# Weight splits of w_a, w_r and w_o on ScalarE and VectorE instead of GpSimd, with another order of work where retention begins and ends

### What is the reference?

```python
def mixer_layer(x, conv_buf, s_prev, pos, g, w_in, conv_w, w_a, w_r, w_o, log_gamma):
    h = rmsnorm(x, g)
    hc, b, c, z_a, q, k, v, z_r, g_a, g_r = jnp.split(h @ w_in, split_at, axis=-1)
    # u = c * hc; conv = causal 3-tap convolution of u
    a = ((b * conv) * jax.nn.silu(z_a)) @ w_a
    # q, k turned by rotary, then per head (4) chunkwise:
    #   o = (q k^T * decay) v + (q s_prev) * q_dec;  s_new = gamma^L s_prev + (k * k_dec)^T v
    o = head_norm(o)
    r = (o * jax.nn.silu(z_r)) @ w_r
    merged = jax.nn.sigmoid(g_a) * a + jax.nn.sigmoid(g_r) * r
    return x + merged @ w_o
```

### What does the change do?

From the third unit of w_a of each layer to the last unit of w_o, `w_hi` is written by ScalarE (`split_high`) and `w_lo` by VectorE (`split_low`); GpSimd keeps the gate units, the first two units of w_a and the small powers. Where retention begins, ScalarE writes `K_hi` ahead of the high part of the fifth product tile, and both engines do the first value tile ahead of the last gate pair's `finish`. Behind the last head VectorE takes the mean and the normalisation of the last outputs ahead of other work.

```diff
@@ -642,6 +642,9 @@
                 u = l * NU + idx
                 s = u % 2
                 pool.wait_ge(raw_loaded[s], 16 * (u // 2 + 1))
+                if idx == U_G and l:
+
+                    pool.wait_ge(weights_split, u)
                 if idx in (U_A, U_A + 1):
                     pool.wait_ge(product_done, 7 * (l * NP + NP - 1) + (M2 if idx == U_A else M6) + 1)
                 elif u >= 2:
@@ -711,17 +714,9 @@
                 split(l, U_A + 1)
                 for h in range(HEADS):
                     hn = l * HEADS + h
-                    split(l, U_A + 2 * h + 2)
                     o_pow(hn, 0, DEC, 8, 1)
                     o_pow(hn, 1, P, 0, 4)
-                    if h < HEADS - 1:
-                        o_pow(hn, 2, P, 4, 4)
-                        split(l, U_A + 2 * h + 3)
-                    else:
-                        split(l, U_A + 2 * h + 3)
-                        o_pow(hn, 2, P, 4, 4)
-                for idx in range(U_R + 2, NU):
-                    split(l, idx)
+                    o_pow(hn, 2, P, 4, 4)
                 if l < LAYERS - 1:
                     split(l + 1, U_G)
             norm_rstd(LAYERS)
@@ -850,6 +845,15 @@
             def high_prod(l, k):
                 act.wait_ge(prod_loaded[k], 16 * (l + 1))
                 do(prod[k][0][:, :], prod[k][2][:, :], ACT.Copy).then_inc(prod_high, 1)
+
+            def split_high(l, idx):
+
+                u = l * NU + idx
+                s = u % 2
+                act.wait_ge(raw_loaded[s], 16 * (u // 2 + 1))
+                act.wait_ge(unit_done, u - 1)
+                act.wait_ge(weights_split, u)
+                do(w_hi[s][:, :], w_raw[s][:, :], ACT.Copy).then_inc(weights_hi, 1)
 
             def take_a(l, m):
 
@@ -945,8 +949,8 @@
                         high_w(l, n + 1, M7)
                         high_w(l, n + 1, M4)
                     else:
-                        for k in range(2, 5):
-                            high_prod(l, k)
+                        high_prod(l, 2)
+                        high_prod(l, 3)
 
                 for h in range(HEADS):
                     hn = l * HEADS + h
@@ -957,12 +961,14 @@
                     act.wait_ge(hc_loaded, 16 * (l + 1))
                     do(K_hi[:, :, :], by_chunk(sm_a), ACT.Identity, scale=hc[:, h, KDEC:KDEC + 1]).then_inc(k_high, 1)
                     if h == 0:
-                        for k in range(5, KT):
+                        for k in range(4, KT):
                             high_prod(l, k)
-                        finish(l, NP - 1)
                     act.wait_ge(a_done, hn * NA + A_V0 + 1)
                     do(V_hi[h % 2][:, :, 0:P], by_chunk(sm_a), ACT.Copy).then_inc(v_high, 1)
+                    if h == 0:
+                        finish(l, NP - 1)
                     take_a(l, 2 * h)
+                    split_high(l, U_A + 2 * h + 2)
                     high_q(l, h)
                     act.wait_ge(decayed_ready, hn + 1)
                     if h == 0:
@@ -985,6 +991,7 @@
                     act.wait_ge(a_done, hn * NA + A_O + 1)
                     squares(hn, 1, P, 0, [by_value(sm_a)[:, c, :] for c in range(4)])
                     take_a(l, 2 * h + 1)
+                    split_high(l, U_A + 2 * h + 3)
                 high_o(l, 2)
                 act.wait_ge(b_done, (l * HEADS + HEADS - 1) * NB + S_O + 1)
                 squares(l * HEADS + HEADS - 1, 2, P, 4, [by_value(sm_b)[:, c, :] for c in range(4)])
@@ -995,9 +1002,12 @@
                 for v in range(2):
                     do(o[6 + v][0][:, :], z[v][:, :], ACT.Copy).then_inc(o_high, 1)
                 for m in range(KT):
+                    split_high(l, U_R + m + 2)
                     high_m(l, m)
 
                 for m in range(KT):
+                    if m + 2 < KT:
+                        split_high(l, U_O + m + 2)
                     act.wait_ge(o_taken, l * KT + m + 1)
                     src = XB[m % 2] if l < LAYERS - 1 else x_end[:, m, :]
                     if l < LAYERS - 1:
@@ -1204,6 +1214,12 @@
             def low_prod(l, k):
                 dve.wait_ge(prod_high, l * KT + k + 1)
                 tt(prod[k][1][:, :], prod[k][2][:, :], prod[k][0][:, :].bitcast(F32), ALU.subtract).then_inc(prod_ready, 1)
+
+            def split_low(l, idx):
+                u = l * NU + idx
+                s = u % 2
+                dve.wait_ge(weights_hi, u + 1)
+                tt(w_lo[s][:, :], w_raw[s][:, :], w_hi[s][:, :].bitcast(F32), ALU.subtract).then_inc(weights_split, 1)
 
             def gate_a(l, m):
                 t = l * KT + m
@@ -1323,17 +1339,23 @@
                     if h:
                         normalise(hn - 1, 2, P, 4, 4, by_value(sm_b))
                         gate_a(l, 2 * h - 1)
+                        split_low(l, U_A + 2 * h + 1)
                     else:
                         for k in range(4, KT):
                             low_prod(l, k)
-                        finish(l, NP - 1)
-                        dve.wait_ge(conv_turned, l + 1)
-                        dve.wait_ge(conv_stored, 32 * l)
-                        V_.tensor_copy(conv_rows[:, :], conv_s_rows).then_inc(conv_copied, 1)
+                            if k == 6:
+                                dve.wait_ge(conv_turned, l + 1)
+                                dve.wait_ge(conv_stored, 32 * l)
+                                V_.tensor_copy(conv_rows[:, :], conv_s_rows).then_inc(conv_copied, 1)
                     dve.wait_ge(v_high, 2 * hn + 1)
                     tt(V_lo[:, :, 0:P], by_chunk(sm_a), V_hi[h % 2][:, :, 0:P].bitcast(F32), ALU.subtract).then_inc(a_free, 1)
+                    if h == 0:
+                        finish(l, NP - 1)
                     if h:
                         gate_o(hn - 1)
+                    if h == 0:
+
+                        dve.wait_ge(g_scaled, 16 * (l + 1))
                     dve.wait_ge(b_done, hn * NB + S_SC + 1)
                     tt(decayed[:, :, :], by_chunk(sm_b), hc[:, h, None, MASK:MASK + CHUNK].to_broadcast([P, NCH, CHUNK]),
                        ALU.mult).then_inc(decayed_ready, 1)
@@ -1344,6 +1366,7 @@
                     dve.wait_ge(sample_copied, hn + 1)
                     tt(Pr[0:DEC, NCH, 0:DEC], score_s, hc[0:DEC, h, MASK:MASK + DEC], ALU.mult).then_inc(c_free, 1)
                     gate_a(l, 2 * h)
+                    split_low(l, U_A + 2 * h + 2)
                     dve.wait_ge(q_high, hn + 1)
                     dve.wait_ge(b_done, hn * NB)
                     tt(q_lo[:, :], qT[:, 0:SEQ], q_hi[:, :].bitcast(F32), ALU.subtract).then_inc(q_split, 1)
@@ -1365,13 +1388,13 @@
                         low_o(l, 0, o[0][2][:, :])
                     mean(hn, 1, P, 0, 4)
                     normalise(hn, 1, P, 0, 4, by_value(sm_a))
-                    if h == HEADS - 1:
-                        low_o(l, 1, o[1][2][:, :])
                 hn = l * HEADS + HEADS - 1
+                split_low(l, U_R + 1)
+                low_o(l, 1, o[1][2][:, :])
+                mean(hn, 2, P, 4, 4)
                 low_o(l, 2, o[2][2][:, :])
-                mean(hn, 2, P, 4, 4)
+                normalise(hn, 2, P, 4, 4, by_value(sm_b))
                 gate_a(l, KT - 1)
-                normalise(hn, 2, P, 4, 4, by_value(sm_b))
                 low_o(l, 3, o[3][2][:, :])
                 gate_o(hn)
                 for k in range(4, 6):
@@ -1385,6 +1408,7 @@
                     for psum, cols in slot_pieces(m % 2):
                         i = tt(cols(XB[m % 2]), psum, cols(XB[m % 2]), ALU.mult)
                     i.then_inc(r_taken, 1)
+                    split_low(l, U_R + m + 2)
                     dve.wait_ge(r_taken, l * KT + m + 1)
                     dve.wait_ge(ain_loaded[m % 2], 16 * (l * (KT // 2) + m // 2 + 1))
                     tt(gate_in[m % 2][:, :], gate_in[m % 2][:, :], XB[m % 2], ALU.add).then_inc(merged_sum, 1)
@@ -1398,6 +1422,8 @@
                     for psum, cols in slot_pieces(m % 2):
                         i = tt(cols(xm), psum, cols(xm), ALU.add)
                     i.then_inc(o_taken, 1)
+                    if m + 2 < KT:
+                        split_low(l, U_O + m + 2)
                     if m == KT - 1:
                         dve.wait_ge(o_taken, l * KT + KT)
                         dve.wait_ge(ssq_added, l * (KT - 1) + KT - 2)
```

### What did one profiled run look like?

One profiled execution on the slowest core, in us unless ns is written; L12 is line 12 of the kernel. 1 busy time (PEld: TensorE's weight loads), 2 busy tenths in 40 slices (PEclk: granted clock), 3 DMA queues, 4 the chain that ended last, 5 costly groups with the idle time before them and its releaser, 6 DMA issues.

```text
span 2330.2 us, 40585 instructions
## 1 busy us (share of the span) xinstructions
PE 2292.0 (98%) x17023; PEld 2268.2 (97%) x17023; DVE 1391.2 (60%) x1432; ACT 803.4 (34%) x1289; POOL 1118.7 (48%) x692
## 2 busy tenths in 40 slices
PE   7999999999999999999999999999999999999998
PEld 7999999999999999899999999999999999999998
DVE  6676767565663465654576776775556535566433
ACT  5433333344444423311134333334433434232000
POOL 4555565556654322254346555664556542324431
PEclk9999999999999999999999999999999999999998
DMA  8222122333442565544452222123334326565432
GB/s 296 84 75 64 47 74 65 103 101 125 131 132 90 197 228 169 204 133 130 124 170 74 65 65 65 56 74 116 128 114 132 113 95 249 181 218 166 142 111 77
DMA packets 252326, 290.38 MB, mean 125 GB/s; under 512 B 8912, under 2 KB 209904, under 8 KB 252144
## 3 DMA queue, kind: packets, MB, share of 16 engines
q1 hardware_dynamic: 252000, 287.73, 38.0%
q10 hardware_dynamic: 144, 0.05, 0.0%
HBM read 203.17 MB, written 84.57 MB: 123 GB/s over the span
## 4 chain that ended last, share of the span: by engine, by line
PE 89%; DVE 4%; ACT 2%; POOL 1%; issue 1%; DMA 1%; SPq 0%; DVEq 0%; ACTq 0%; POOLq 0%
PE ps L1494 60%; PE ps L1536 23%; DVE t_lo L1094 1%; PE ps L1640 1%; PE ps L1585 1%; DMA prod_raw<-prod_keep 1%; PE ps L1574 1%; POOL power L694 1%; PE ps L1483 1%; DVE V L1226 1%; POOL s_lo L660 0%; PE ps L1450 0%; PE ps L1545 0%; PE ps L1543 0%; DVE t_raw L1084 0%
## 5 line engine op out<-in xcount | busy, mean ns | idle before, releaser
L1494 PE MATMUL ps<-t_hi,s_hi 128*128 128x272 f32 x3808 | 787.5, 288 | 1.1 <-ACT snap L817 1.1
L1494 PE MATMUL ps<-t_hi,s_lo 128*128 128x272 f32 x3808 | 788.2, 288 | 0.0
L1494 PE MATMUL ps<-t_lo,s_hi 128*128 128x272 f32 x3808 | 785.0, 288 | 0.0
L1494 PEld LDWEIGHTS ps<-t_hi,s_hi 128*128 128x128 f32 x3808 | 598.8, 188 | 1.7 <-issue 1.5
L1494 PEld LDWEIGHTS ps<-t_lo,s_hi 128*128 128x128 f32 x3808 | 598.4, 189 | 0.0
L1494 PEld LDWEIGHTS ps<-t_hi,s_lo 128*128 128x128 f32 x3808 | 594.4, 189 | 0.0
L1127 DVE TENSOR_TENSOR e<-ps,snap 128x544 f32<-128x544 f32 x272 | 196.0, 723 | 519.0 <-PE ps L1494 390.6
L660 POOL TENSOR_TENSOR s_lo<-w_pair,s_hi 128x512 fp32r<-128x512 f32 x136 | 229.9, 1690 | 316.1 <-ACT s_hi L807 316.1
L817 ACT ACTIVATE snap<-ps 128x544 f32<-128x544 f32 x272 | 169.1, 622 | 433.8 <-PE ps L1494 433.5
L649 POOL TENSOR_TENSOR w_hi<-w_raw,zero 128x1024 fp32r<-128x1024 f32 x56 | 109.3, 1952 | 408.3 <-PE ps L1536 183.2
L671 POOL TENSOR_TENSOR sA<-w_pair 128x512 f32<-128x512 f32 x68 | 88.9, 1307 | 236.7 <-DVE s_lo L1115 219.5
(11 more groups left out here) (231 smaller groups left out, 3662.9 us busy)
## 6 DMA issues: line engine op xcount, KB each, us to landing
w_pair<-in_w_in_dram SPq DMA_DIRECT2D x136, 512.0 KB, 5.1
xs<-x_keep SPq DMA_DIRECT2D x16, 544.0 KB, 5.9
prod_keep<-e SPq DMA_DIRECT2D x16, 544.0 KB, 2.7
v_keep<-e SPq DMA_DIRECT2D x16, 544.0 KB, 6.7
z_keep<-e SPq DMA_DIRECT2D x16, 544.0 KB, 3.7
prod_raw<-prod_keep SPq DMA_DIRECT2D x16, 544.0 KB, 6.4
vT<-v_keep SPq DMA_DIRECT2D x16, 544.0 KB, 7.4
U<-ga_keep SPq DMA_DIRECT2D x16, 544.0 KB, 5.0
```

Of the source, the lines that this page charges most:

```text
L1494: i = mm(ps[:, r + p, 0:PART], s[j][:, k, :], b[operand][:, k, p * PART:(p + 1) * PART], start=(FRESH[j] and k == 0 and t == 0), stop=(k = ...
```

### How long did it take before?

| | us |
|---|---|
| median of three executions | 2330.55 |
| the profiled execution's own time | 2332.0 |
| span of its trace | 2330.2 |
| TensorE busy | 2292.0 (98%) |
| VectorE busy | 1391.2 (60%) |
| GpSimd busy | 1118.7 (48%) |
| ScalarE busy | 803.4 (34%) |
| GpSimd writing `w_hi`, 56 times, mean 1952 ns | 109.3 |
| GpSimd writing `w_lo`, 56 times, mean 2786 ns | 156.0 |

### Faster or slower?

Slower: a run takes 0.70% more time than it did.

The changed kernel takes 2347.91 us (median of six executions, 2345.59 to 2350.0) against 2331.10 us of the kernel before (six, 2329.9 to 2334.61). The ratio is 1.0070, 95% interval 1.0059 to 1.0080: slower by 0.7%, 16.8 us. The forecast was 2346 us, between 2337 and 2352.

What follows compares the result with a forecast made beforehand. TensorE, 98% busy, was taken to bound the kernel. Per layer 7.0 (wait) + 1.7 (clock) - 1.0 (last head) = 7.7 us, over two layers 15.4 us, gave 2346 us, range 2337 to 2352.

Steps and rivals of the forecast that it cites:

- The wait: Head 0: ScalarE waits for the third w_a unit's load, delaying V_lo and TensorE's keys by values; +7.0 us per layer.
- The clock: Head 0: TensorE's idle stretch of some 8 us also lowers the granted clock, worth about 1.7 us per layer.
- Heads 1 to 3: Heads 1 to 3: units load early, the extra 1.1 to 1.2 us per unit fits into slack; no change.
- The last head: Behind the last head: normalisation some 3.6 us earlier, but gate_o stays behind the low part of o_raw 3; -1.0 us per layer.
- The new order at the turn: Head 0, ahead of the load wait: the new order wins 0.9 us, no help against the +7.0 us per layer.
- The other side: Head 0: the unit lands before ScalarE asks, near 811 us; both reorderings show alone, -0.9 - 1.0 per layer, 2326.8 us.

### Why the forecast held, and which steps of it missed

The kernel was forecast to take 2346 us and took 2347.91. The cause is that ScalarE, not GpSimd, now waits for the load of the third w_a unit of each layer, 8.76 us in layer 0, in front of `q_hi`, `Pr_hi` and the second `V_hi`, which it has to write before TensorE can go on. TensorE then stands idle for 7.8 us per layer in front of the first product of keys by values, and runs at half clock for a while after. With only this unit moved to ScalarE and VectorE the kernel took 2349.83 us against 2330.26; with everything else of the change kept and this unit back on GpSimd it took 2328.14 us; with its split kept on ScalarE and VectorE but later in their programs 2328.54 us; and with its load requested 18 us earlier 2329.00 us.

Below, "the turn" is the stretch of TensorE's work from the first row tile of w_a to the tile behind the second product of keys by values, "the heads" the stretch from there to the first row tile of w_r, and "the last head" the stretch from there to the tile behind the last transposes of the head outputs.

- *The wait: in layer 0 `V_lo` ready at 825.5 us instead of 817.3, so keys by values +7.0 us per layer.* `V_lo` ended at 824.8. Counted from the first w_a tile, keys by values started 6.25 us later in layer 0 (24.92 to 31.17 us) and 6.95 us later in layer 1 (24.75 to 31.70). The step held. One row of the kernel before was enough for it: GpSimd sat idle for 30.96 us until that load was there, and began its split at 820.24 us. ScalarE takes its instructions in order, as VectorE does; the Trainium skill says so of the queues of ScalarE, VectorE and GpSimd (PSUM — Partial Sum Buffer, Engine vs sequencer instructions: "strict FIFO"), and the trace agrees: `q_hi`, which the kernel before had run at 812.17, started only at 820.44, right behind the split.
- *The clock: another 1.7 us per layer, for an idle stretch of some 8 us.* This term was too small. From the start of the first keys by values to the tile behind the second took 4.37 us before and 6.58 us after in layer 0, and 4.36 and 7.08 us in layer 1: 2.2 and 2.7 us. With only the third unit moved it was 2.2 and 1.8 us. The 1.7 us had been taken from a drop behind the last head that came after shorter gaps.
- *Heads 1 to 3: the units are loaded early and the extra time per unit fits into slack, no change.* The heads took 140.38 us before and 140.37 us after in layer 0, and between 140.28 and 140.39 us in all six kernels. The slack carried 1.06 us more per unit on ScalarE and 1.21 us on VectorE in full.
- *The last head: -1.0 us per layer, as the normalisation comes 3.6 us earlier but the last transposes stay behind an o tile that lands late.* The mechanism held: the transposes of the outputs still waited for `z`, and `z` for the low part of that o tile, so that of the 3.6 us only 0.75 us in layer 0 and 1.12 us in layer 1 reached the start of the first transposes. As a sum, the step missed: the stretch went from 15.47 to 13.19 us in one layer and from 13.95 to 15.55 in the other, because the clock fell in different layers of the two executions. The forecast had treated the drop as fixed. Over all six profiled executions, the stretches in which the granted clock stayed at 1.00 took 13.95 us with the old order of VectorE's work there (one) and 12.66 to 13.19 us with the new (three); those in which it fell took 15.47 to 15.50 us (three) and 14.20 to 15.74 us (five). The means of all, 15.1 and 14.2 us, differ by 0.9 us, but single stretches of one order differ by 1.5 to 3.1 us, so this agrees with the forecast and does not show it. The worth of this order alone was not timed.
- *The new order at the turn: 0.9 us earlier, of no help behind the wait for the load.* Hidden it was, but it is worth more: with the wait out of the way the turn took 27.7 to 28.0 us in layer 0 against 29.29, and 26.7 to 27.4 us in layer 1 against 29.11: 1.3 to 2.4 us. The kernel before waited 1.50 and 1.33 us there for `K_lo`; no kernel with the new order did.
- *The other side, had the load been there in time: 2326.8 us.* Three kernels took that wait away: 2328.1, 2328.5 and 2329.0 us, against 2330.3 of before. So the change without its one flaw gains 1.3 to 2.1 us, about 0.1%, and not the 3.8 us of the forecast; the 95% interval of one of the three ratios includes 1, and none reaches below 0.9978. Where the rest went stays open.

The sum per layer was forecast as 7.7 us and came out as 9.0 us in the profiled pair and 8.4 us by the medians (16.8 us over two layers). In the profiled pair the wait was 0.4 us less than forecast (6.6 against 7.0, mean of the layers), the clock at the turn 0.8 us more (2.5 against 1.7), the last head gave back 0.3 us instead of 1.0, and 0.3 us lies outside these stretches. So the total came close in part because the first of these offsets some of the others.

### What carries over to other kernels?

Before an operation is moved to another engine, look at the idle time in front of it, and at what ended it. Where that is a long wait for a transfer, the operation's own duration is not its price: on an engine with work behind it the wait is paid by all of that work, even if the engine is only a third busy. Such an operation goes behind the last thing that the critical engine needs, or its load is requested earlier; set against the kernel before, the one took 18.5 us off here and the other 18.1 us.

### What did the runs show of the hardware?

- GpSimd's splits had slowed some of VectorE's operations, and TensorE lost nothing by it (the heads took 140.38 us before and 140.37 us after). In heads 1 to 3 of layer 0 VectorE's `X` times `U` took 1846 ns on average in the kernel before and 1278 ns in the changed one, and the small `rstds` 660 against 219 ns (lines of VectorE, kernel before, then after: busy us, mean ns):

```profile
L1212 DVE TENSOR_TENSOR X<-X,U 128x1088 f32<-128x1088 f32 x6 | 11.1, 1846 | 0.0
...
L1223 DVE TENSOR_SCALAR rstds<-power,hc 128x4 f32<-128x4 f32 (+1 forms) x9 | 5.9, 660 | 5.4 <-POOL power L694 5.4
```

```profile
L1228 DVE TENSOR_TENSOR X<-X,U 128x1088 f32<-128x1088 f32 x6 | 7.7, 1278 | 0.0
L1222 DVE TENSOR_TENSOR w_lo<-w_raw,w_hi 128x1024 fp32r<-128x1024 f32 x6 | 7.3, 1214 | 0.0
...
L1239 DVE TENSOR_SCALAR rstds<-power,hc 128x4 f32<-128x4 f32 (+1 forms) x9 | 2.0, 219 | 5.4 <-POOL power L697 5.4
```

  The mean of the kernel before hides two kinds: its six `X` times `U` took 2.40 to 2.43 us where GpSimd was writing `w_lo` and 1.27 us where it stood idle, three of each. The first two, with GpSimd's row beside the slow one:

```profile
841.33 2.38 POOL L651 TENSOR_TENSOR w_lo<-w_raw,w_hi 128x1024 fp32r<-128x1024 f32 x1
842.45 2.40 DVE L1212 TENSOR_TENSOR X<-X,U 128x1088 f32<-128x1088 f32 x1
...
859.84 1.27 DVE L1212 TENSOR_TENSOR X<-X,U 128x1088 f32<-128x1088 f32 x1
```

  The slow ones look like a wait for GpSimd's instruction to end: in each of the three, `X` ended 1.15 us after `w_lo` had, a little less than the 1.27 us that it takes alone. The normalisation just before it (`V` from a PSUM tile and `rstds`, 841.31) ran beside the same `w_lo` in its usual 1.22 us. VectorE got back 3.4 + 3.9 us and spent 7.3 us on `w_lo`: over the whole kernel it is busy 20 us less (1371.2 against 1391.2) although it has 44 operations more. For `X` times `U`, which reads two operands from SBUF, this agrees with the Trainium skill (GPSIMD Engine Reference, Key points: GpSimd shares its SBUF interfaces with VectorE, with contention for instructions with two SBUF inputs); `rstds` has a single tensor input of four columns and was slowed too, three times to 1.0 us and once to 1.86 us, each time beside GpSimd's `w_hi`, and ended each time 0.03 us after it.
- The same short waits may bring the granted clock down or not. The same stretch of the same kernel before ran at 0.50 for some 3 us in layer 0 and at 1.00 in layer 1, after the same waits of 1.6, 1.2 and 0.8 us; the two stretches differ by 1.5 us (15.47 against 13.95). In the changed kernel one wait of 2.89 us left the clock at 1.00 and one of 2.54 us did not. The Trainium skill reports the like for the start of a kernel (TensorE: Matmul & The Clock Gate, Part 1): the number of matmuls at the low clock differs from run to run of one kernel.
